# A recurrence kernel on one core: the low parts of the keys subtracted on VectorE instead of GpSimd

## The chip, the cores and the metric

One core of a Trainium2 chip. The metric is the device time of one execution in microseconds. The engines are named TensorE (PE, with its weight loads as PEld), VectorE (DVE), ScalarE (ACT), GpSimd (POOL) and SyncE (SP).

## The reference

One layer over a prompt of 2048 positions by 1024 features, and the same layer for 8 decode sequences of 4 positions. A pre-RMSNorm with shift and scale, one input projection of 1024 by 3072, then two groups of heads. Group A is a convolution of width 4, two block-diagonal gates and a linear recurrence over time. Group B, which the change concerns, is a recurrence with a forget gate:

```
f = lbh + (1.0 - lbh) * jax.nn.sigmoid(frh)
logf = jnp.log(jnp.maximum(f, F_MIN))
k = (1.0 - lbh) * jax.nn.sigmoid(-frh)
...
A = jnp.einsum('bthk,btshk,bshk->bhts', qc, dec, kc)
o = (jnp.einsum('bhts,bshv->bthv', A, vc)
     + jnp.einsum('bthk,bhkv->bthv', qc * jnp.exp(b), S))
```

Here dec is the product of the forget factors between position s and position t. Both groups are multiplied by SiLU gates and pass one output projection, a post-RMSNorm, a gate and the residual.

## The kernel before

**Tiling.** The prompt is cut into 8 bodies of 256 positions (`BODIES`, `T`). One body projects its columns, runs the recurrence of group B for two pairs of heads (p = 0 and p = 1), convolution and scan of group A for two pairs of channel blocks (p = 0 and 1), and multiplies the output projection of the body before. Nearly all large products are made of three: each f32 operand is held as a high and a low part of 16 bits, and `split3` (L429) multiplies high by high, high by low, and low by high.

**The level chain.** Inside a block of 128 positions the decay matrix is built without exponents, in levels l = 0 to 7. Level 0 is the diagonal. At level l the positions form blocks of m = 2^(l-1); queries of the odd blocks meet keys of the even blocks (`odd`, `even`), and both are then multiplied by products of the forget factors. Per half p and level:

- ScalarE, `heads` (L912, L916): rounds the even keys to `khi`, then the odd queries to `qhi`; for level 0 `k_head` (L904) and `q_out` (L899, L900) do it for all 512 columns. Level 1 uses the keys of level 0.
- GpSimd, `k_rest` (L1768 for level 0, L1772 for levels 2 to 7): `klo` = `kk` - `khi`.
- VectorE, `operands` (L1244, L1250): `qrl` or `qlo` = `qq` less its high part. `take` (L1278, L1286): copies the product of level l-2 from PSUM (`lev`) into `am` under a mask. `carry` (L1266, L1268, L1272): multiplies queries, keys and factors for the next level; the keys only once `klo` is there (`k_lo`).
- TensorE, `level` (L495 to L497): 12 small products into `lev`, once `q_lo`, `k_lo` and the take of level l-2 are there. Its own order is written out in `body`: the levels stand between halves of the projections.

**Order of the work.** Each engine has a queue written out by hand, with semaphores between them: `body` on TensorE (L582), ScalarE (L1026), VectorE (L1414) and GpSimd (L1775). On GpSimd, in the order of the queue before: `bounds(n, 0)` multiplies the keys and scales the forget gate (L1714, L1718); `k_rest(n, 0, 0)`; `h_save(n - 1, 1)` keeps the last state of the scan; `halo_in` sets the convolution's first columns (both are copies through L1707, as is `y_head`); then `k_rest` of levels 2 and 3; then `y_head(n - 1)`, which rounds 1024 columns of the body before for the output projection, and waits for `y_ok`, `u_ps` and `wo_lo`. `gated_i` (L1734) and `gated_a` (L1740) are products of group A. In the first body GpSimd also makes low parts of the output weights (`rest`, L1759), and VectorE those of the input weights (`rest`, L1396).

On VectorE a body begins with the scan of the body before (`recur`, L1360 to L1369), then `forget` (L1229), which waits for GpSimd's scaled gate, then the chain of p = 0. In between stand `y_rest` (L1224) behind levels 3 and 4 and `y_split` (L1373) behind level 5. In p = 1 the convolutions (`conv`, L1345, L1347) stand ahead of level 3 and behind level 6; `input_scale` (L1353, L1355) follows level 7, ScalarE's root and the next body's `hnh` depend on it, and `hn_rest` (L1389) makes `hnl`.

Of the kernel before, what the change touches and what calls it, by code (L numbers as in the profile page):

```python
# [37 lines left out]
ALU = mybir.AluOpType  # L38
# [21 lines left out]
LEVELS = 7  # L60
# [16 lines left out]
def build(nc, x_prompt, x_sample, state_rglru_h, state_rglru_conv, state_hgrn_S, c_prompt, c_sample, ada_w, ada_b,  # L77
          pre_norm_w, post_norm_w, w_in, conv_w, conv_b, rg_wa, rg_ba, rg_wx, rg_bx, rg_lambda, hg_lb_logits,
          hg_onorm_w, w_out, y_prompt, y_sample, h_prompt, conv_prompt, S_prompt, h_sample, conv_sample, S_sample):
    with ExitStack() as ctx:  # L80
# [37 lines left out]
        kk = sb("kk", [P, 2 * T])  # L118
# [5 lines left out]
        khi = [sb(f"khi{i}", [P, 2 * T], F16) for i in range(2)]  # L124
        klo = [sb(f"klo{i}", [P, 2 * T], BF16) for i in range(2)]
# [139 lines left out]
        def k_set(l):  # L265
            return max(l - 1, 0) % 2
# [4 lines left out]
        def even(t, l):  # L271
            return blocks(t, 1 << (l - 1))[:, :, 0, :]
# [925 lines left out]
        def _(dve):  # L1198
# [39 lines left out]
            def operands(n, p, l):  # L1238
# [9 lines left out]
                if l >= 2:  # L1248
                    level_done(n, p, l - 2)
                V.tensor_tensor(packed(qlo[l % 2][:, :], l), odd(qq[:, :], l), packed(qhi[l % 2][:, :], l), ALU.subtract)\  # L1250
                    .then_inc(q_lo.sem, 1)

            def carry(n, p, l):

                m = 1 << (l - 1)
                nb = 2 * T // (2 * m)
                j = LEVELS * p + l
                if l == 1:
                    dve.wait_ge(q_f.sem, q_f.at(n, p + 1))
                else:  # L1260
                    dve.wait_ge(q_upd.sem, q_upd.at(n, j - 1))
                    dve.wait_ge(g_upd.sem, g_upd.at(n, j - 1))
                dve.wait_ge(q_lo.sem, q_lo.at(n, p * (LEVELS + 1) + l + 1))
                g = products(m)
                qo, ke = odd(qq[:, :], l), even(kk[:, :], l)
                V.tensor_tensor(qo, qo, g[:, :, 0:1].to_broadcast([P, nb, m]), ALU.mult).then_inc(q_upd.sem, 1)  # L1266
                dve.wait_ge(k_lo.sem, k_lo.at(n, j))
                V.tensor_tensor(ke, ke, g[:, :, 1:2].to_broadcast([P, nb, m]), ALU.mult).then_inc(k_upd.sem, 1)  # L1268
                if p == 0 and l == LEVELS:
                    level_done(n, 0, LEVELS - 1)  # L1270
                o = goff(2 * m)
                V.tensor_tensor(gg[:, o:o + nb], g[:, :, 0], g[:, :, 1], ALU.mult).then_inc(g_upd.sem, 1)  # L1272
# [141 lines left out]
            def body(n, first, last_body):  # L1414
                def weights(*which):
                    if first:
                        for c in which:
                            rest(c)

                if not first:  # L1420
                    recur(n - 1, 1)
                weights(3)
                forget(n, 0)
                weights(4)
                operands(n, 0, 0)
                operands(n, 0, 1)
                carry(n, 0, 1)
                for l in range(2, LEVELS + 1):
                    operands(n, 0, l)
                    take(n, 0, l - 2)  # L1430
                    carry(n, 0, l)
                    if l in (2, 4, 6):
                        weights(5 + l // 2 - 1)
                    if not first and l in (3, 4):
                        y_rest(n - 1, l - 3)
                    if not first and l == 5:
                        y_split(n - 1)
                take(n, 0, LEVELS - 1)
                level_done(n, 0, LEVELS)
                if not first:  # L1440
                    if n == 1:
                        dve.wait_ge(gp_sb, 2)
                    m_out(n - 1, 0)
                take(n, 0, LEVELS)
                weights(8)
                if last_body:
                    dve.wait_ge(dv("xsq_d"), 2)
                    link(V.tensor_tensor(xssq[0:TD, 0:1], xssq[0:TD, 0:1], xssq[0:TD, 1:2], ALU.add))
                    rsqrt_steps(1, xssq[0:TD, 0:1], xrs[0:TD, :, 0:1], D, 0, dv("newt_xd"))
                    V.tensor_scalar(xin[0:TD, 0, :], xin[0:TD, 0, :], xrs[0:TD, 0, 0:1], None, ALU.mult).then_inc(dv("xn"), 1)  # L1450
                elif not first:
                    x_stats(n + 1)
                state(n, 0, 0)
                if not first:
                    m_out(n - 1, 1)
                state(n, 0, 1)
                if not (first or last_body):
                    x_scale(n + 1, 0, 1)
                rows(n, 0)
                weights(9)  # L1460
                if not first:
                    x_out(n - 1, 0)
                forget(n, 1)
                weights(10)
                operands(n, 1, 0)
                operands(n, 1, 1)
                carry(n, 1, 1)
                operands(n, 1, 2)
                take(n, 1, 0)
                carry(n, 1, 2)  # L1470
                if first:
                    dve.wait_ge(mod_ps, 6)
                    gate = by_chunk(aux[0], KT)
                    link(V.tensor_tensor(gpt[:, :, :], gate, adab[:, 2 * KT:3 * KT, :], ALU.add))
                    V.tensor_tensor(gpt[:, :, :], gpt[:, :, :], post, ALU.mult).then_inc(gate_ok, 1)
                conv(n, 0)
                for l in (3, 4):
                    operands(n, 1, l)
                    take(n, 1, l - 2)
                    carry(n, 1, l)  # L1480
                    if l == 3:
                        weights(11)
                if first:
                    x_stats(n + 1)
                    x_scale(n + 1, 0, 1)
                for l in range(5, LEVELS + 1):
                    operands(n, 1, l)
                    take(n, 1, l - 2)
                    carry(n, 1, l)
                    if l == 6:  # L1490
                        conv(n, 1)
                level_done(n, 1, LEVELS - 1)
                input_scale(n, 0)
                take(n, 1, LEVELS - 1)
                recur(n, 0)
                if not last_body:
                    hn_rest(n + 1, 0)
                else:
                    decode_in()
                level_done(n, 1, LEVELS)  # L1500
                if not last_body:
                    hn_rest(n + 1, 1)
                take(n, 1, LEVELS)
                if not last_body:
                    hn_rest(n + 1, 2)
                    hn_rest(n + 1, 3)
                if not first:
                    m_out(n - 1, 2)
                state(n, 1, 0)
                if not first:  # L1510
                    m_out(n - 1, 3)
                state(n, 1, 1)
                rows(n, 1)
                input_scale(n, 1)
                if not first:
                    x_out(n - 1, 1)
# [182 lines left out]
        def _(pool):  # L1699
# [60 lines left out]
                                           ALU.subtract)  # L1760
                last.then_inc(wo_lo, 1)

            def k_rest(n, p, l):

                pool.wait_ge(k_hi.sem, k_hi.at(n, LEVELS * p + max(l, 1)))
                if l == 0:
                    pool.wait_ge(k_ok.sem, k_ok.at(n, 2 * p + 2))
                    G.tensor_tensor(klo[0][:, :], kk[:, :], khi[0][:, :], ALU.subtract).then_inc(k_lo.sem, 1)  # L1768
                    return
                pool.wait_ge(k_upd.sem, k_upd.at(n, LEVELS * p + l - 1))  # L1770
                s = k_set(l)
                G.tensor_tensor(even(klo[s][:, :], l), even(kk[:, :], l), even(khi[s][:, :], l), ALU.subtract)\  # L1772
                    .then_inc(k_lo.sem, 1)

            def body(n, first):  # L1775
                bounds(n, 0)
                k_rest(n, 0, 0)
                if not first:
                    h_save(n - 1, 1)
                halo_in(n, 0)  # L1780
                for l in range(2, LEVELS + 1):
                    k_rest(n, 0, l)
                    if l == 3 and not first:
                        y_head(n - 1)
                bounds(n, 1)
                k_rest(n, 1, 0)
                k_rest(n, 1, 2)
                halo_save(n, 0)
                k_rest(n, 1, 3)
                k_rest(n, 1, 4)  # L1790
                halo_in(n, 1)
                k_rest(n, 1, 5)
                gated_i(n, 0)
                k_rest(n, 1, 6)
                halo_save(n, 1)
                gated_a(n, 0)
                if first:
                    rest(0)
                k_rest(n, 1, 7)
                h_save(n, 0)  # L1800
                if first:
                    rest(1)
                gated_i(n, 1)
                gated_a(n, 1)
                if first:
                    rest(2)
                    rest(3)
# [94 lines left out]
```

## Time and profile before

| | us |
|---|---|
| median of 3 runs | 954.21 (952.94 to 954.56) |
| profiled execution | 949.82 |
| its span, first to last instruction | 948.0 |
| TensorE busy | 883.1 |
| VectorE busy | 681.3 |
| ScalarE busy | 510.7 |
| GpSimd busy | 259.5 |

A row of the profile names line, engine, operation, the tile written and the tiles read, shapes and a count; then the busy time in us, the mean of one in ns, and the idle time of the engine just before such instructions with what ended most of it. A row of the timeline gives start and duration in us, counted from the first instruction, and in brackets the idle time before it and who ended it. A matmul's duration is longer than the step to the next one, since matmuls are pipelined: starts tell the pace.

### The profile page before, as it was taken

The page shows a single profiled execution, that of the slowest core. Times are in us where ns is not written, and L with a number is a line of the kernel's source. Part 1 is how long each engine was busy: PE and PEld are TensorE (multiplying, and loading weights), DVE is VectorE, ACT ScalarE, POOL GpSimd, SP SyncE. Part 2 cuts the span into 40 slices and gives each one's busy share as a digit, 9 for nine tenths or more (in the row PEclk, how much of TensorE's full clock was granted, in tenths as well). Part 3 has the DMA queues.
Part 4 walks back from the last instruction along what each step waited for, and adds up shares of the span by engine and source line. Part 5 has one row for each costly group of instructions (what it writes and reads, how often), then busy time and mean ns, then how long its engine had stood idle before and what let it go on. Part 6 is the DMA issues. An engine that isn't in the chain of part 4 may idle for free.

```text
span 948.0 us, 20981 instructions
## 1 busy us (share of the span) xinstructions
PE 883.1 (93%) x8178; PEld 650.4 (69%) x8235; DVE 681.3 (72%) x1791; ACT 510.7 (54%) x1057; POOL 259.5 (27%) x348
## 2 busy tenths in 40 slices
PE   5889948899999999999999999999999999999884
PEld 5648847468675877579666877588757966697742
DVE  3586795768677776867686877778686768587766
ACT  2665468434763367536753377436852575436531
POOL 6031345602242222313140224212241214032400
PEclk9999987999999999999999999999999999999997
DMA  9965111100110010100110011001010101010234
GB/s 364 386 255 209 46 45 45 67 2 24 46 68 1 24 46 24 45 4 21 45 68 1 24 46 67 2 23 46 20 49 1 47 1 53 2 46 1 73 107 139
DMA packets 21821, 61.19 MB, mean 65 GB/s; under 512 B 2844, under 2 KB 11888, under 8 KB 18140
## 3 DMA queue, kind: packets, MB, share of 16 engines
q1 hardware_dynamic: 21724, 59.86, 17.0%
q8 instruction: 65, 1.06, 0.5%
q14 instruction: 32, 0.26, 0.1%
HBM read 48.90 MB, written 10.95 MB: 63 GB/s over the span
## 4 chain that ended last, share of the span: by engine, by line
PE 53%; DVE 20%; ACT 14%; issue 8%; DMA 2%; POOL 2%; SPq 0%; DVEq 0%; ACTq 0%; POOLq 0%
PE ring L429 43%; DVE xc L1347 5%; DMA work<-in_ada_w_dram 2%; DVE qlo L1250 2%; DVE kk L1268 2%; ACT hnh L1000 2%; ACT okv L997 2%; DVE qq L1266 1%; PE okv L518 1%; ACT L972 1%; ACT aux L997 1%; ACT wih L1024 1%; PE okv L520 1%; PE okv L519 1%; DVE xc L1345 1%
## 5 line engine op out<-in xcount | busy, mean ns | idle before, releaser
L429 PE MATMUL ring<-hnh,wih 128*128 128x256 bf16 (+1 forms) x1152 | 288.9, 262 | 2.4 <-DVE hnl L1389 2.2
L429 PE MATMUL ring<-hnl,wih 128*128 128x256 f16 (+1 forms) x1152 | 288.8, 262 | 0.0
L429 PE MATMUL ring<-hnh,wil 128*128 128x256 bf16 (+1 forms) x1152 | 288.8, 262 | 0.0
L429 PE MATMUL ring<-woh,work 128*128 128x512 f16 x512 | 162.4, 379 | 1.3
L1772 POOL TENSOR_TENSOR klo<-kk,khi 128x256 bf16<-128x256 f32 x96 | 75.3, 784 | 227.6 <-ACT khi L912 227.2
L429 PEld LDWEIGHTS ring<-hnh,wih 128*128 128x128 f16 x1152 | 109.8, 98 | 15.4 <-DVE hnl L1389 2.8
L429 PEld LDWEIGHTS ring<-hnl,wih 128*128 128x128 f16 x1152 | 109.8, 98 | 11.9
L429 PEld LDWEIGHTS ring<-hnh,wil 128*128 128x128 bf16 x1152 | 109.8, 98 | 11.5
L1250 DVE TENSOR_TENSOR qlo<-qq,qhi 128x256 f16<-128x256 f32 x112 | 66.5, 593 | 67.1 <-ACT qhi L916 57.7
L912 ACT ACTIVATE khi<-kk 128x256 f16<-128x256 f32 x96 | 40.4, 421 | 115.3 <-DVE kk L1268 90.6
L429 PE MATMUL ring<-wih,hnh 128*128 128x512 f16 x256 | 97.1, 379 | 2.4 <-ACT kk L895 1.3
L429 PE MATMUL ring<-wih,hnl 128*128 128x512 f16 x256 | 97.0, 379 | 1.7
L429 PE MATMUL ring<-wol,work 128*128 128x512 bf16 x231 | 87.5, 379 | 0.0
L429 PEld LDWEIGHTS ring<-woh,work 128*128 128x128 bf16 (+1 forms) x512 | 50.2, 98 | 54.0 <-ACT sil L946 0.4
L429 PE MATMUL ring<-wil,hnh 128*128 128x512 bf16 x224 | 84.9, 379 | 0.0
L1714 POOL TENSOR_TENSOR kk<-kk,cols 128x256 f32<-128x256 f32 x32 | 24.3, 780 | 210.6 <-ACT kk L895 210.6
L916 ACT ACTIVATE qhi<-qq 128x256 bf16<-128x256 f32 x112 | 46.0, 411 | 39.6 <-DVE qq L1246 39.6
L922 ACT ACTIVATE ring<-ring 128x512 f32<-128x512 f32 x32 | 18.7, 584 | 90.3 <-DVE work L1317 90.3
L495 PE MATMUL lev<-qhi,khi 128*128 128x64 bf16 x448 | 51.2, 193 | 11.0 <-DVE am L1286 11.0
L1347 DVE SCALAR_TENSOR_TENSOR xc<-xa,par,xc 128x256 f32<-128x256 f32 x96 | 57.3, 637 | 1.7
L1317 DVE TENSOR_TENSOR work<-ring,gp 128x512 f32<-128x512 f32 x32 | 22.0, 689 | 49.5 <-PE ring L429 49.5
L1286 DVE COPY_PREDICATED am<-lmask,lev 128x256 f32<-128x256 uint8 (+1 forms) x112 | 56.9, 508 | 0.1
(356 smaller groups left out, 1905.2 us busy)
## 6 DMA issues: line engine op xcount, KB each, us to landing
xin<-in_x_prompt_dram SPq DMA_DIRECT2D x16, 512.0 KB, 3.6
work<-in_x_prompt_dram SPq DMA_DIRECT2D x16, 512.0 KB, 4.2
out_dram<-work SPq DMA_DIRECT2D x16, 512.0 KB, 2.6
work<-in_ada_w_dram SPq DMA_DIRECT2D x4, 1024.0 KB, 7.5
woh<-in_ada_w_dram SPq DMA_DIRECT2D x4, 1024.0 KB, 12.2
wol<-in_w_in_dram SPq DMA_DIRECT2D x4, 1024.0 KB, 13.5
work<-in_w_in_dram SPq DMA_DIRECT2D x4, 1024.0 KB, 10.1
woh<-in_w_in_dram SPq DMA_DIRECT2D x4, 1024.0 KB, 9.6
```

Of the source, the lines that this page charges most:

```text
L429: last = mm(out, a(k), b(k), start=start and k == ks[0] and j == 0, stop=stop and k == ks[-1] and j == 2)
L495: mm(o, kh[:, a], qh[:, b], start=True, stop=False)
L912: A(even(khi[k_set(l)][:, :], l), even(kk[:, :], l), ACT.Copy).then_inc(k_hi.sem, 1)
L916: A(packed(qhi[l % 2][:, :], l), odd(qq[:, :], l), ACT.Copy).then_inc(q_hi.sem, 1)
L997: A(bank[:, T * i:T * i + T], bank[:, T * i:T * i + T], ACT.Identity, scale=sc1[:, k, 0:1], bias=shf[:, k, 0:1]).then_inc(aff.sem, 1)
L1000: A(hnh[:, 2 * j:2 * j + 2, :], bank[:, :].rearrange("p (k t) -> p k t", k=2), ACT.Copy).then_inc(hn_hi.sem, 1)
L1250: V.tensor_tensor(packed(qlo[l % 2][:, :], l), odd(qq[:, :], l), packed(qhi[l % 2][:, :], l), ALU.subtract)\
L1286: V.copy_predicated(a[:, :, :, 1, :], msk, x).then_inc(amask.sem, 1)
L1317: V.tensor_tensor(mg[:, 512 * c:512 * c + 512], ring[c][:, :], gp[:, 512 * c:512 * c + 512], ALU.mult)\
L1347: V.scalar_tensor_tensor(xc[:, p, c, :], src, w, xc[:, p, c, :], ALU.mult, ALU.add).then_inc(cvc.sem, 1)
L1714: G.tensor_tensor(kk[:, cols], kk[:, cols], omlb[:, hd:hd + 1].to_broadcast([P, T]), ALU.mult)\
L1772: G.tensor_tensor(even(klo[s][:, :], l), even(kk[:, :], l), even(khi[s][:, :], l), ALU.subtract)\
```

## The change

`k_rest` moves from GpSimd's program to VectorE's, unchanged in what it computes. On VectorE it stands directly ahead of `operands` of its level, ahead of `operands(n, p, 0)` for level 0. Its wait for `k_ok` (the keys multiplied by GpSimd) goes; ScalarE's `khi`, for which it still waits, is made from the same keys. GpSimd keeps bounds, halos, states, gated products and output heads, in the old order without the subtractions.

```diff
@@ VectorE @@
+            def k_rest(n, p, l):
+                dve.wait_ge(k_hi.sem, k_hi.at(n, LEVELS * p + max(l, 1)))
+                if l == 0:
+                    V.tensor_tensor(klo[0][:, :], kk[:, :], khi[0][:, :], ALU.subtract).then_inc(k_lo.sem, 1)
+                    return
+                dve.wait_ge(k_upd.sem, k_upd.at(n, LEVELS * p + l - 1))
+                s = k_set(l)
+                V.tensor_tensor(even(klo[s][:, :], l), even(kk[:, :], l), even(khi[s][:, :], l), ALU.subtract)\
+                    .then_inc(k_lo.sem, 1)
...
                 forget(n, 0)
                 weights(4)
+                k_rest(n, 0, 0)
                 operands(n, 0, 0)
                 operands(n, 0, 1)
                 carry(n, 0, 1)
                 for l in range(2, LEVELS + 1):
+                    k_rest(n, 0, l)
                     operands(n, 0, l)
...
                 weights(10)
+                k_rest(n, 1, 0)
                 operands(n, 1, 0)
                 operands(n, 1, 1)
                 carry(n, 1, 1)
+                k_rest(n, 1, 2)
                 operands(n, 1, 2)
...
                 for l in (3, 4):
+                    k_rest(n, 1, l)
                     operands(n, 1, l)
...
                 for l in range(5, LEVELS + 1):
+                    k_rest(n, 1, l)
                     operands(n, 1, l)
@@ GpSimd @@
             def body(n, first):
                 bounds(n, 0)
-                k_rest(n, 0, 0)
                 if not first:
                     h_save(n - 1, 1)
                 halo_in(n, 0)
-                for l in range(2, LEVELS + 1):
-                    k_rest(n, 0, l)
-                    if l == 3 and not first:
-                        y_head(n - 1)
+                if not first:
+                    y_head(n - 1)
                 bounds(n, 1)
-                k_rest(n, 1, 0)
-                k_rest(n, 1, 2)
                 halo_save(n, 0)
-                k_rest(n, 1, 3)
-                k_rest(n, 1, 4)
                 halo_in(n, 1)
-                k_rest(n, 1, 5)
                 gated_i(n, 0)
-                k_rest(n, 1, 6)
                 halo_save(n, 1)
                 gated_a(n, 0)
                 if first:
                     rest(0)
-                k_rest(n, 1, 7)
                 h_save(n, 0)
```

## Rows read from the trace of the kernel before

**Rows 1.** The page: busy times of the engines, and the group of small subtractions.

```profile
PE 883.1 (93%) x8178; PEld 650.4 (69%) x8235; DVE 681.3 (72%) x1791; ACT 510.7 (54%) x1057; POOL 259.5 (27%) x348
...
L1772 POOL TENSOR_TENSOR klo<-kk,khi 128x256 bf16<-128x256 f32 x96 | 75.3, 784 | 227.6 <-ACT khi L912 227.2
```

**Rows 2.** Busy us by stage; then granted clock, DMA share, GB/s.

```profile
45.00:167.00 122.00, 101.11 (x933) 79.30 (x934) 89.41 (x175) 76.54 (x128) 46.01 (x45) 0.92 0.32 125
167.00:270.00 103.00, 98.89 (x825) 71.48 (x833) 73.19 (x195) 56.52 (x123) 28.64 (x36) 1.00 0.09 32
...
374.00:477.00 103.00, 102.00 (x857) 74.48 (x862) 76.53 (x201) 57.07 (x123) 26.66 (x33) 1.00 0.09 32
```

The columns of rows 2 are the stretch, its length, then PE, PEld, DVE, ACT and POOL.

**Rows 3.** TensorE's waits, 190 to 890 us, then 45 to 167: total, times, longest.

```profile
PE okv L518 <- DVE hnl L1389: 3.4, 6, 0.6
...
PE lev L495 <- DVE am L1286: 11.0, 4, 5.6
```

**Rows 4.** Timeline of GpSimd, body 3, p = 0.

```profile
379.26 1.15 POOL L1768 TENSOR_TENSOR klo<-kk,khi 128x512 bf16<-128x512 f32 x1
...
380.70 0.65 POOL L1707 TENSOR_TENSOR xa<-halo,stat 128x6 f32<-128x6 f32 x1
384.24 0.75 POOL L1772 TENSOR_TENSOR klo<-kk,khi 128x256 bf16<-128x256 f32 x1 [2.88 <-ACT khi L912]
...
387.82 2.07 POOL L1707 TENSOR_TENSOR work<-sil,stat 128x1024 bf16<-128x1024 f32 x1
```

**Rows 5.** Timeline of VectorE, body 3, p = 0.

```profile
379.32 1.37 DVE L1229 TENSOR_SCALAR ff<-ff 128x512 f32<-128x512 f32 x1 [0.47 <-POOL ff L1718]
380.61 0.68 DVE L1244 TENSOR_TENSOR qrl<-qq,qrh 128x512 f16<-128x512 f32 x1
...
382.39 0.43 DVE L1250 TENSOR_TENSOR qlo<-qq,qhi 128x256 f16<-128x256 f32 x1 [0.50 <-ACT qhi L916]
...
384.51 0.75 DVE L1250 TENSOR_TENSOR qlo<-qq,qhi 128x256 f16<-128x256 f32 x1 [0.49 <-ACT qhi L916]
...
385.80 0.41 DVE L1266 TENSOR_TENSOR qq<-qq,gg 128x256 f32<-128x256 f32 x1
...
388.59 1.59 DVE L1266 TENSOR_TENSOR qq<-qq,gg 128x256 f32<-128x256 f32 x1
...
398.68 0.41 DVE L1286 COPY_PREDICATED am<-lmask,lev 128x256 f32<-128x256 uint8 x1
```

**Rows 6.** VectorE's waits over the whole span: total, times, longest.

```profile
DVE qlo L1250 <- ACT qhi L916: 57.7, 70, 2.2
```

**Rows 7.** Timeline of TensorE: first product of levels 0 and 6, body 3, p = 0.

```profile
382.08 0.22 PE L495 MATMUL lev<-qrh,khi 128*128 128x128 bf16 x1
...
400.04 0.19 PE L495 MATMUL lev<-qhi,khi 128*128 128x64 bf16 x1
```

**Rows 8.** Timeline of body 3, p = 1, three engines.

```profile
426.11 0.69 DVE L1244 TENSOR_TENSOR qrl<-qq,qrh 128x512 f16<-128x512 f32 x1 [0.21 <-ACT qq L900]
...
429.93 0.22 PE L495 MATMUL lev<-qrh,khi 128*128 128x128 bf16 x1
...
448.13 3.82 DVE L1347 SCALAR_TENSOR_TENSOR xc<-xa,par,xc 128x256 f32<-128x256 f32 x6
...
449.08 0.74 POOL L1772 TENSOR_TENSOR klo<-kk,khi 128x256 bf16<-128x256 f32 x1
```

**Rows 9.** Line L1229 alone: shortest, median and longest in ns, first and last start.

```profile
L1229 DVE TENSOR_SCALAR ff<-ff x16: 414/1370/1375, 48.5 to 837.4; 128x512 f32<-128x512 f32 x16
```

**Rows 10.** Timeline of body 1, p = 0, three engines.

```profile
173.33 1.15 POOL L1768 TENSOR_TENSOR klo<-kk,khi 128x512 bf16<-128x512 f32 x1
...
174.68 0.68 DVE L1244 TENSOR_TENSOR qrl<-qq,qrh 128x512 f16<-128x512 f32 x1
...
175.46 0.22 PE L495 MATMUL lev<-qrh,khi 128*128 128x128 bf16 x1 [2.30 <-DVE qrl L1244]
```

**Rows 11.** Busy us by stage, columns as in rows 2, body 0.

```profile
135.00:140.00 5.00, 0.82 (x12) 0.66 (x12) 4.58 (x11) 1.79 (x2) 0.40 (x1) 0.50 0.61 210
```

More of the change, by code:

```diff
@@ L1761, in rest @@
                 last.then_inc(wo_lo, 1)
[L1763 to L1773, printed above, removed]
             def body(n, first):
                 bounds(n, 0)
-                k_rest(n, 0, 0)
                 if not first:
```

## The prediction

> **What bounds the kernel now.** I first read how full each engine is: TensorE is busy for 883.1 us of 948.0, VectorE for 681.3, GpSimd for 259.5 [rows 1]. The average hides two regimes, so next I read the busy times by stage. The first body (about 45 to 167 us) is slack: TensorE 101.11 of 122.00 us, with the granted clock below full; the middle bodies are not: 102.00 of 103.00 [rows 2]; after them comes the decode tail. Third, who waited for whom. Between 190 and 890 us TensorE's real waits are six of 0.6 us, all for `hnl`; in the first body it waited four times for the masked levels, 11.0 us [rows 3]. So in bodies 2 to 7 nothing that VectorE or GpSimd does costs time unless it arrives after TensorE wants it. The question for each moved instruction is therefore its margin to TensorE, and no busy share answers it. I take body 3 (about 374 to 477 us) as the pattern for 2 to 7.
>
> **What the change moves.** 112 subtractions (14 per body: one of 128x512 and six of 128x256 in each half p) leave GpSimd for VectorE; GpSimd took 784 ns for each of the 96 small ones [rows 1] and 1.15 us for a large one [rows 4]. On VectorE I price the large one as `qrl`, the same shape and operand kinds: 0.68 us, of which the next instruction hides 0.07 [rows 5]; the small one as an undisturbed `qlo` or L1266: 0.41 to 0.43. That is 16 x 0.61 + 96 x 0.41 = 49 us more VectorE work, 6 us in a body where 76.53 of 103.00 is used [rows 2]. No DMA moves and SP's queue is untouched. The new wait (VectorE on ScalarE's `khi`) has `qlo`, the take and the three products of the level queued behind it, and TensorE's next level and ScalarE's next `khi` behind those.
>
> **The chain of one level.** ScalarE rounds `khi`, then `qhi`; VectorE waits for `qhi` 70 times, 57.7 us in all [rows 6]. The subtraction needs only `khi`, so its first third of a microsecond falls into that wait. And `qlo` is faster without a neighbour: at 382.39, alone, it takes 0.43 us; at 384.51, beside GpSimd's subtraction (384.24 to 384.99), 0.75 [rows 4, 5]. In a level where VectorE waits, GpSimd's presence cost 0.3 and the new instruction costs 0.1 to 0.2 beyond the wait: nil, or 0.2 us gained. In a level where it doesn't wait (3 to 5 of p = 0, where `y_rest` and `y_split` fill in) it costs 0.41 less 0.27. The tightest place there is level 6: its mask is copied by 399.09 and TensorE starts at 400.04 [rows 5, 7], a margin of 0.95, and ScalarE's SiLU work ahead of `khi` takes up most of what VectorE was late. I cost the small subtractions at nothing in bodies 2 to 7; without these covers they would cost up to 12 x 0.41 = 5 us a body.
>
> **Half p = 1.** The large subtraction falls ahead of `qrl`, which already waits for ScalarE until 426.11, and VectorE gains there since GpSimd no longer holds the port; TensorE needs `qrl` only at 429.93 [rows 8]. At level 6 the new instruction waits for GpSimd's gated product like `qlo` did and makes the level 0.27 us later. The convolution behind it (3.82 us for six, some 0.45 each when undisturbed) was held twice: by GpSimd's squares, and that anchor stays, and by its level-7 subtraction at 449.08, 0.4 us, which goes [rows 8]. The level-7 subtraction adds 0.41 back. `input_scale`, on which the 0.6 us waits hang, stays where it is: 0, between -0.3 and +0.3 a body.
>
> **Where it costs: level 0 of p = 0.** GpSimd's order was bounds, large subtraction, `h_save`, `halo_in`, then a pause for `khi` of level 2, and `y_head` only behind level 3, at 387.82 for 2.07 us [rows 4]. Take the subtractions out and nothing stands between `halo_in` and `y_head`: its waits (`y_ok`, `u_ps` of the body before) are long fulfilled. So `y_head` starts some 7 us sooner, in the stretch in which VectorE has to make `qrl` for level 0. What `y_head` does to a VectorE operation with two SBUF inputs is in rows 5: L1266 beside it took 1.59 us instead of 0.41 and ended 0.29 after it, 0.13 less than its own time. `forget`, with one input, took 1.37 beside the large subtraction (until 380.41) against 0.414 alone, and also ended 0.28 after it [rows 5, 9]. The two engines take turns: `halo_in`, issued at 380.70 during `qrl`, ended 0.06 behind `qrl` [rows 4, 5].
> The sum for body 3, from where the large subtraction began, 379.26 (the bounds ahead of it are unchanged): `h_save` and `forget` 0.6 (379.9; before 380.69); `halo_in` and the large subtraction 0.7 (380.6); `y_head`, waiting by then, 1.85 (from 2.07, of which 0.27 was its wait for `qlo`; 382.4); the blocked `qrl` ends 0.68 - 0.13 = 0.55 later, 382.95. If `y_head` gets in ahead of the subtraction the end is the same, for all of them are in series. Before, `qrl` ended at 381.29 and TensorE started level 0 at 382.08 unhindered [rows 5, 7]. In body 1, where it did wait, it started 0.10 after `qrl` [rows 10]. So level 0 starts at 383.05 instead of 382.08: 1.0 us lost in each of bodies 2 to 7, 6.0 us. `y_head`'s hold of level 3 goes, but nobody was waiting there. Level 1 follows at 382.95 + 0.61 for the product, 0.5 for `qhi` and 0.5 for `qlo`, 384.6, and TensorE asks for it 2.99 us behind level 0 (six levels from 382.08 to 400.04 [rows 7]), at 386.0: enough margin, and the same holds behind it.
> **Body 1** has no margin: GpSimd's large subtraction begins at 173.33 and TensorE waits for `qrl` until 175.46 [rows 10]. The same 3.69 us (382.95 less 379.26) give `qrl` at 177.02, level 0 at 177.12: 1.7 us.
> **Body 0** has no `y_head`. The large subtractions stand before `qrl` and add 0.6 where TensorE waits; the small ones go from GpSimd, where they were locked behind the weight splits, to VectorE, about 0.1 to 0.4 each side; the last wait of 5.6 us hangs on VectorE and GpSimd taking turns, and changes by 0.0 to 0.3. Net 0.2 us, between -2 and +2.
> Tail: unchanged. **Sum:** 0.2 + 1.7 + 6.0 = 7.9 us. The profiled execution took 949.82 us (span 948.0) and would take 957.7; the median of the three runs is 954.21, 0.5% above it, so I forecast 954.2 + 7.9 = 962 us.
> Ends of the unknown term (whether and how long `y_head` delays `qrl`): nothing, if it comes behind; and 2.07 + 0.69, with nothing returned by `forget`, less 0.69 of margin = 2.1 us in bodies 2 to 7 and 2.8 in body 1, which gives 970. I take 1.0 since each piece has a row of its own kind.
>
> **A rule against this.** The rows show GpSimd holding up operations on VectorE and the reverse, by turns [rows 4, 5]. The Trainium skill says in "SBUF — State Buffer", Who interferes with whom, that VectorE's second port pair is GpSimd's only one, an exclusive lock for a whole instruction, whoever is first. By that rule the 94 us of GpSimd subtractions were never really beside VectorE's work, and bringing them home should cost nothing and free the port: the sum would be zero or a small gain. It is right about the levels, but it also governs `y_head`.
>
> **Rivals.** (a) *`y_head` loses the race*: VectorE goes through the large subtraction and `qrl` back to back, `qrl` ends near 381.4 and `y_head` falls on L1246 and level 1, with margins of 0.4 to 0.7 left. For it: `qrl` follows its predecessor at once, and `y_head` has three waits to pass. Against: in every body GpSimd's pending instruction got its turn. Then 954.4 us, no change. (b) *The freed port wins*, the other side: as (a), and the convolution and `input_scale` end earlier, so that the six waits of 0.6 vanish (3.4 us) and body 0's waits shrink by 1: 954.2 - 4.4 = 950 us. Its place is `input_scale` of p = 0, and it decides if that starts 0.3 us or more earlier against TensorE; against it stands the anchor of the squares. (c) *The clock*: around the first body's wait of 5.6 us TensorE's clock was granted at 0.50, that is 1.2 GHz [rows 11]; the body's mean of 0.92 over 122 us makes some 20 us at that level [rows 2]. The wait in body 1 grows from 2.3 to 4 us. A like episode there, with TensorE the bound, would cost 5 to 10 more: 969 us. Against: around the old wait of 2.3 us it stayed at 1.00 [rows 2]. That the change does not do what it says can be left out: the instructions move in the diff.
>
> **How the numbers follow.** Forecast as summed, 957 to 967: 0.70. (a) 0.12, (b) 0.09, (c) 0.09. A measurement of this kernel can tell about 0.2%, 1.9 us, from no change. Slower: 0.70 + 0.09 = 0.79; within: 0.12; faster: 0.09. The range 954.5 to 968 holds the forecast's 0.70, half of (a) and half of (c), 0.80; it leaves out (b).
>
> **What would show it.** `y_head` beginning within 1.5 us of the bounds' end in every body; one long VectorE operation (about 2.4 us) beside it, `qrl` or the large subtraction; a new TensorE wait of 0.8 to 1.2 us on L495 in bodies 2 to 7, named with L1244, and about 4 us in body 1; `qlo` near 0.42 us in the mean instead of 0.593; VectorE busy 700 to 725 us. I am wrong if level 0 starts unhindered, or if new waits stand at levels 2 to 7 (then VectorE's added work was not covered).

## The result and the profile after

The changed kernel takes 957.51 us (median of 6, 954.78 to 958.79) against 953.58 us before (median of 6, 950.93 to 954.56): a ratio of 1.0043, 95% interval 1.0023 to 1.0063. A second measurement, beside the experiments below, gave 1.0031 (1.0019 to 1.0043). So it is slower, by 3 to 4 us; 8 were forecast. The profiled executions are further apart than the medians (span 956.7 against 948.0), and single runs of one kernel lie up to 4 us apart. I therefore compare medians, and inside the traces the step from one body to the next, taken between the `forget` instructions of p = 0 in bodies 2 and 7: 276.01 and 792.55 before, 280.69 and 799.22 after, by five: 103.31 us a body before, **103.70** after.

The page of the changed kernel, on the lines that answer to [rows 1], with the groups of the moved subtraction and of `qlo`:

```profile
PE 894.6 (94%) x8235; PEld 654.3 (68%) x8235; DVE 686.9 (72%) x1903; ACT 511.2 (53%) x1057; POOL 165.7 (17%) x236
...
L1261 DVE TENSOR_TENSOR klo<-kk,khi 128x256 bf16<-128x256 f32 x96 | 44.2, 461 | 36.5 <-ACT khi L912 36.5
...
L1250 DVE TENSOR_TENSOR qlo<-qq,qhi 128x256 f16<-128x256 f32 x112 | 46.9, 419 | 13.3 <-ACT qhi L916 8.0
```

GpSimd has lost its 94 us, but VectorE, with 112 instructions more, is busier by only 5.6 us: a good part of what it showed as busy before was time in which it was held up. `qlo` fell from 593 to 419 ns in the mean. TensorE's waits between 190 and 895 us, as total, times and longest, against the first line of [rows 3]:

```profile
PE lev L495 <- issue: 3.0, 6, 0.5
PE okv L518 <- DVE hnl L1400: 1.9, 6, 0.3
```

A new wait of 0.5 us stands in each of bodies 2 to 7, at level 0, and the old one of 0.6 is down to 0.3. The profile names no engine for the new wait ("issue"). Where the new one comes from is to be seen in the timelines of body 3, p = 0, in the changed kernel. GpSimd, against [rows 4]:

```profile
384.33 0.19 POOL L1724 TENSOR_TENSOR cols<-xc,stat 128x2 f32<-128x2 f32 x1
384.48 0.40 POOL L1724 TENSOR_TENSOR xa<-halo,stat 128x6 f32<-128x6 f32 x1
384.85 2.33 POOL L1724 TENSOR_TENSOR work<-sil,stat 128x1024 bf16<-128x1024 f32 x1
```

VectorE, against [rows 5]:

```profile
384.39 0.43 DVE L1229 TENSOR_SCALAR ff<-ff 128x512 f32<-128x512 f32 x1 [0.46 <-POOL ff L1735]
384.74 0.69 DVE L1257 TENSOR_TENSOR klo<-kk,khi 128x512 bf16<-128x512 f32 x1
385.35 2.38 DVE L1244 TENSOR_TENSOR qrl<-qq,qrh 128x512 f16<-128x512 f32 x1
387.64 0.68 DVE L1246 TENSOR_TENSOR qq<-qq,ff 128x512 f32<-128x512 f32 x1
```

TensorE, against [rows 7]:

```profile
387.82 0.22 PE L495 MATMUL lev<-qrh,khi 128*128 128x128 bf16 x1 [0.49 <-issue]
```

`y_head` starts 0.52 us behind the bounds' end instead of some 8.5 us, waits for the large subtraction (until 385.43), works until 387.18, and `qrl`, issued at 385.35, needs 2.38 us instead of 0.68 and ends 0.55 behind it. TensorE starts 0.09 after that. In body 1, three engines on one timeline, against [rows 10]:

```profile
175.97 2.33 POOL L1724 TENSOR_TENSOR work<-sil,stat 128x1024 bf16<-128x1024 f32 x1
...
176.47 2.38 DVE L1244 TENSOR_TENSOR qrl<-qq,qrh 128x512 f16<-128x512 f32 x1
...
178.94 0.27 PE L495 MATMUL lev<-qrh,khi 128*128 128x128 bf16 x1 [3.65 <-DVE qrl L1244]
```

The wait of 2.30 us has become 3.65. Together that is 6 x 0.40 + 1.35 = 3.7 us, which is of the size of the measured 3 to 4. A stretch at half clock in body 1 of this trace costs some 1.5 us more there; the last section weighs it.

The place behind p = 1 gained. VectorE there, against [rows 8]:

```profile
453.74 3.37 DVE L1358 SCALAR_TENSOR_TENSOR xc<-xa,par,xc 128x256 f32<-128x256 f32 x6
457.03 0.42 DVE L1261 TENSOR_TENSOR klo<-kk,khi 128x256 bf16<-128x256 f32 x1
...
458.77 0.68 DVE L1364 SCALAR_TENSOR_TENSOR rr<-xc,rr 128x512 f32<-128x512 f32 x1
```

GpSimd's squares of the same body in the changed kernel, then the squares and VectorE's `input_scale` in the kernel before:

```profile
453.41 1.19 POOL L1757 TENSOR_TENSOR xc<-aa 128x512 f32<-128x512 f32 x1 [1.71 <-ACT aa L983]
```

```profile
447.98 1.04 POOL L1740 TENSOR_TENSOR xc<-aa 128x512 f32<-128x512 f32 x1 [0.90 <-ACT aa L983]
```

```profile
453.27 0.69 DVE L1353 SCALAR_TENSOR_TENSOR rr<-xc,rr 128x512 f32<-128x512 f32 x1
```

`input_scale` starts 70.95 us behind TensorE's level 0 of the same body (458.77 less 387.82); before it was 71.19 (453.27 less 382.08). GpSimd's squares, which I had taken for a fixed anchor, are sooner as well: 65.59 us (453.41) against 65.90 (447.98).

### The profile page after: what moved, and what is told of

The parts are those of the page before. It is cut to its first block, busy times and chain, and to the rows that moved or that the text cites. A ratio compares the mean times of both kernels' runs of the same rounds, so it can differ in the third digit from the quotient of the medians.

```text
span 956.7 us, 21022 instructions
## 1 busy us (share of the span) xinstructions
PE 894.6 (94%) x8235; PEld 654.3 (68%) x8235; DVE 686.9 (72%) x1903; ACT 511.2 (53%) x1057; POOL 165.7 (17%) x236
## 4 chain that ended last, share of the span: by engine, by line
PE 56%; DVE 18%; ACT 12%; issue 8%; DMA 2%; POOL 2%; SPq 1%; DVEq 0%; ACTq 0%; POOLq 0%
PE ring L429 46%; DVE xc L1358 5%; DMA work<-in_ada_w_dram 2%; DVE qlo L1250 2%; ACT hnh L1000 2%; DVE kk L1279 2%; PE okv L518 2%; DVE qq L1277 2%; ACT okv L997 2%; PE okv L520 1%; PE okv L519 1%; ACT aux L997 1%; DVE xc L1356 1%; POOL wol L1776 1%; PE lev L495 1%
## 5 line engine op out<-in xcount | busy, mean ns | idle before, releaser
L429 PE MATMUL ring<-wol,work 128*128 128x512 bf16 x256 | 97.6, 381 | 0.0
L429 PE MATMUL ring<-wil,hnh 128*128 128x512 bf16 x256 | 97.3, 380 | 0.0
L1261 DVE TENSOR_TENSOR klo<-kk,khi 128x256 bf16<-128x256 f32 x96 | 44.2, 461 | 36.5 <-ACT khi L912 36.5
L1250 DVE TENSOR_TENSOR qlo<-qq,qhi 128x256 f16<-128x256 f32 x112 | 46.9, 419 | 13.3 <-ACT qhi L916 8.0
L495 PEld LDWEIGHTS lev<-qhi,khi 128*128 128x128 f16 x448 | 41.6, 98 | 18.5 <-DVE am L1297 10.7
```

The costliest lines, as they stand in the source:

```text
L429: last = mm(out, a(k), b(k), start=start and k == ks[0] and j == 0, stop=stop and k == ks[-1] and j == 2)
L495: mm(o, kh[:, a], qh[:, b], start=True, stop=False)
L1261: V.tensor_tensor(even(klo[s][:, :], l), even(kk[:, :], l), even(khi[s][:, :], l), ALU.subtract)\
```

## The experiments

Theory A: the loss is `y_head` alone, which takes the port that VectorE needs for `qrl`. Theory B: the large subtraction on VectorE is by itself too much ahead of level 0. For each kernel the table has the ratio to the kernel before, measured on the same chip, and from its one trace the step per body (as above) and three waits of TensorE: at level 0 in bodies 2 to 7, for `hnl` (as in body 3), and at level 0 of body 1. Only e3 and e6 have an `hnl` wait far from the others of its trace, the first: 0.69 and 0.78 us.

| kernel | median us | ratio (95%) | us per body | level 0 / `hnl` / body 1 |
|---|---|---|---|---|
| before | 953.6 | 1 | 103.31 | 0 / 0.56 / 2.30 |
| changed, first | 957.5 | 1.0043 (1.0023 to 1.0063) | 103.70 | 0.49 / 0.31 / 3.65 |
| changed, again | 956.6 | 1.0031 (1.0019 to 1.0043) | 103.76 | 0.50 / 0.35 / 3.66 |
| e1, `y_head` held | 950.6 | 0.9977 (0.9965 to 0.9989) | 103.07 | 0 / 0.33 / 1.95 |
| e2, behind `qrl` | 950.2 | 0.9973 (0.9961 to 0.9984) | 103.07 | 0 / 0.34 / 1.95 |
| e3, large one back | 951.3 | 0.9983 (0.9971 to 0.9994) | 103.09 | 0 / 0.34 / 2.30 |
| e4, before, `y_head` early | 952.0 | 0.9992 (0.9979 to 1.0005) | 103.32 | 0 / 0.57 / 2.30 |
| e5, p = 1 back | 951.5 | 0.9983 (0.9968 to 0.9998) | 103.29 | 0 / 0.56 / 1.95 |
| e6, level 7 back | 950.2 | 0.9969 (0.9954 to 0.9983) | 103.15 | 0 / 0.40 / 1.96 |
| e7, levels 3 to 5 back | 951.8 | 0.9988 (0.9974 to 1.0001) | 103.37 | 0 / 0.63 / 1.96 |
| e8, `y_head` twice | 959.7 | 1.0066 (1.0049 to 1.0084) | 103.73 | 0.50 / 0.33 / 3.65 |
| e9, in four quarters | 952.0 | 0.9982 (0.9966 to 0.9997) | 103.12 | 0 / 0.36 / 2.39 |

**The changed kernel again.** No edit.

> The changed kernel once more, on the chip of the next three, for a second measure of the whole effect and of its spread. The traces give 0.40 us for each of bodies 2 to 7 (103.71 against 103.31) and 1.3 us for body 1's longer wait, 3.7 us together: a ratio of 1.003 to 1.005. If the changed profile's extra stretches at half clock belong to the change, 1.007 or more.

1.0031: nearer to the traces' 3.7 us than to the 1.007 of the other case. Its trace and the first both show half clock for a few us at level 0 of body 1; see the last section.

**e1: `y_head` held in its old place.**

```diff
                 if not first:
+                    pool.wait_ge(k_lo.sem, k_lo.at(n, 3))
                     y_head(n - 1)
```

> The changed kernel with one wait more: GpSimd starts y_head only once VectorE has made klo of level 3 (its old place). Theory A (the loss is y_head's read of SBUF in front of qrl): the wait of TensorE on level 0 in bodies 2 to 7 goes (0.65 us each: 0.49 shown and 0.16 of modelled matmul end), that of body 1 falls from 3.65 to about 2.3 us, and the gain behind p = 1 stays: 103.05 us from one y_head to the next instead of 103.69, about 952 us in all, 0.994 to 0.996 of the changed kernel and a little under the kernel before. Theory B (the large subtraction on VectorE is itself too much ahead of level 0): 103.5 or more per body, 956 us.

VectorE and then GpSimd of e1, body 3:

```profile
383.05 0.68 DVE L1244 TENSOR_TENSOR qrl<-qq,qrh 128x512 f16<-128x512 f32 x1
```

```profile
389.72 2.01 POOL L1724 TENSOR_TENSOR work<-sil,stat 128x1024 bf16<-128x1024 f32 x1 [7.12 <-DVE klo L1261]
```

Theory A: 103.07 us a body against 103.05 expected, and `qrl` takes its own 0.68 us again. The one wait wins 0.63 us a body and 1.7 us in body 1. That body's wait is 1.95 us and not the 2.3 expected: with the large subtraction on VectorE, `forget` is no longer held by it. What is left of the change is a gain: e1 beats the kernel before by 0.11 to 0.35%. B is out.

**e2: `y_head` directly behind `qrl`.**

```diff
                 if not first:
+                    pool.wait_ge(q_lo.sem, q_lo.at(n, 1))
                     y_head(n - 1)
```

> As the changed kernel, but y_head waits only for qrl. Theory A: the product L1246 is already issued when y_head starts, so y_head runs mostly in VectorE's 0.5 us wait for qhi and makes qlo of level 1 about 1.3 us late, inside its margin: 103.05 us per body, about 952 us. Rival (the place behind qrl has too little margin too): TensorE waits at level 1 or 2 instead, 103.3 to 103.6 us per body, 954 to 956 us.

VectorE of e2 in body 3:

```profile
380.95 0.68 DVE L1244 TENSOR_TENSOR qrl<-qq,qrh 128x512 f16<-128x512 f32 x1
381.55 0.68 DVE L1246 TENSOR_TENSOR qq<-qq,ff 128x512 f32<-128x512 f32 x1
382.74 1.53 DVE L1250 TENSOR_TENSOR qlo<-qq,qhi 128x256 f16<-128x256 f32 x1 [0.50 <-ACT qhi L916]
```

`y_head` (381.71 to 383.98 in that trace) falls into the 0.5 us in which VectorE waits for `qhi`, and makes `qlo` of level 1 1.1 us late, for which nobody waits. It starts some 1.2 us later than in the changed kernel, counted from the end of the bounds; this place decides, not the early hour as such.

**e3: the large subtraction of p = 0 back on GpSimd.** The definition of `k_rest` stands there again too, as in e5 to e7, and is not shown.

```diff
@@ VectorE @@
-                k_rest(n, 0, 0)
@@ GpSimd @@
                 bounds(n, 0)
+                k_rest(n, 0, 0)
```

> As the changed kernel, but the large subtraction of p = 0 is back on GpSimd between bounds and h_save; the small ones and those of p = 1 stay on VectorE, y_head stays directly behind halo_in. Theory A: qrl ends before y_head gets the port, level 0 waits for nothing in bodies 2 to 7, 103.05 us per body, about 952 us. If y_head costs a wait wherever it stands early (rival), 103.4 or more per body and 955 us.

103.09: with one GpSimd instruction more ahead of it, `y_head` comes one turn later, behind `qrl`. Only body 1 keeps its old 2.30 us, since `forget` is held up again.

**e4: the kernel before with `y_head` early.**

```diff
                 halo_in(n, 0)
+                if not first:
+                    y_head(n - 1)
                 for l in range(2, LEVELS + 1):
                     k_rest(n, 0, l)
-                    if l == 3 and not first:
-                        y_head(n - 1)
```

> The kernel before with one line moved: y_head directly behind halo_in, all subtractions still on GpSimd. Theory A: no loss, since the large subtraction still lets qrl through first: 103.31 us per body and 953.6 us, a ratio of 0.998 to 1.002. If the early place alone were the cause: 103.9 us per body and 957 us.

103.32 and no change. So neither half of the edit costs anything by itself: e3 and e4 have `y_head` early, e1 and e2 have the large subtraction on VectorE, and only both together lose.

**e8 and e9: how long is VectorE held?** e8 repeats the copy of `y_head`, behind a semaphore of the first; e9 cuts it into four.

```diff
@@ e8 @@
-                copy(yh[:, 0:CT, :], sil[:, :, :]).then_inc(yh_ok.sem, 1)
+                copy(yh[:, 0:CT, :], sil[:, :, :]).then_inc(yh_one, 1)
+                pool.wait_ge(yh_one, n + 1)
+                copy(yh[:, 0:CT, :], sil[:, :, :]).then_inc(yh_ok.sem, 1)
@@ e9 @@
-                copy(yh[:, 0:CT, :], sil[:, :, :]).then_inc(yh_ok.sem, 1)
+                for c in range(CT):
+                    last = copy(yh[:, c, :], sil[:, c, :])
+                last.then_inc(yh_ok.sem, 1)
```

> As the changed kernel, but y_head is done twice (a second copy of the same 1024 columns, behind the first's semaphore). If the engines take turns, the second copy comes behind qrl and holds L1246 for about 1.9 us: level 0 is as late as before (a wait of 0.49 us), level 1 is late by up to 1 us, 103.7 to 104.8 us per body. If GpSimd keeps the port as long as it has work, qrl waits for both and level 0 is 1.9 us later still: 105.6 us per body and 970 us.

> As the changed kernel, y_head in its early place, but cut into four copies of 256 columns. If a VectorE instruction waits only for the one GpSimd instruction that holds the port, qrl is held for about 0.6 us instead of 1.7 and ends before TensorE wants it: no wait on level 0 in bodies 2 to 7, 103.07 us per body, about 951 us. If the four run as one: 103.7 us per body and 957 us.

VectorE of e8, body 3:

```profile
382.74 2.38 DVE L1245 TENSOR_TENSOR qrl<-qq,qrh 128x512 f16<-128x512 f32 x1
385.04 2.38 DVE L1247 TENSOR_TENSOR qq<-qq,ff 128x512 f32<-128x512 f32 x1
```

VectorE and then GpSimd of e9, body 3:

```profile
381.38 1.10 DVE L1244 TENSOR_TENSOR qrl<-qq,qrh 128x512 f16<-128x512 f32 x1
382.40 1.10 DVE L1246 TENSOR_TENSOR qq<-qq,ff 128x512 f32<-128x512 f32 x1
384.00 0.82 DVE L1250 TENSOR_TENSOR qlo<-qq,qhi 128x256 f16<-128x256 f32 x1 [0.50 <-ACT qhi L916]
```

```profile
380.88 3.66 POOL L1724 TENSOR_TENSOR work<-sil,stat 128x256 bf16<-128x256 f32 x4
```

One instruction at a time: the second copy in e8 holds the next VectorE instruction, not `qrl`, and the step per body is 103.73. By itself that leaves open whether the short pause between the copies, at the semaphore, let `qrl` in; e9 has no semaphore between its copies, and VectorE has its turn there too. In e9 each of three instructions in a row is held by one quarter, 0.4 us each, `qrl` ends in time, and the level 0 wait is gone without `y_head` having moved. e8's median is some 3 us above the changed kernel's. That belongs to the decode tail: VectorE waits 2.15 us for the last body's `y_head` there instead of 0.18, and from `forget` of body 7 to the end its trace takes 160.4 us, those of the changed kernel 157.5 and 156.7.

**e5, e6, e7: where the gain of 0.25 us a body comes from.** All three are e1 with subtractions of p = 1 back on GpSimd, in their old places: e5 those of levels 2 to 7, e6 level 7 alone, e7 levels 3 to 5. The edit of e6:

```diff
@@ VectorE @@
                 for l in range(5, LEVELS + 1):
-                    k_rest(n, 1, l)
+                    if l < LEVELS:
+                        k_rest(n, 1, l)
@@ GpSimd @@
                 if first:
                     rest(0)
+                k_rest(n, 1, 7)
                 h_save(n, 0)
```

> As e1 (y_head held), but the six small subtractions of p = 1 back on GpSimd, in their old places. If the 0.24 us that each body gained behind p = 1 comes from them: 103.31 us per body, the wait for hnl at 0.56 again, and 1.5 us more than e1. If it came from p = 0 or the large subtraction: 103.07 as in e1.

> As e1, with only the level-7 subtraction of p = 1 back on GpSimd. Theory C (the gain starts at level 4, whose faster qlo lets ScalarE and so GpSimd's squares start 0.3 us sooner): the convolution is held 0.4 longer but VectorE has 0.41 less to do behind it, 103.07 us per body, wait for hnl 0.3. Theory D (the gain is the hold that level 7 put on the convolution): 103.31 and 0.56.

> As e1, with the subtractions of levels 3, 4 and 5 of p = 1 back on GpSimd, 2, 6 and 7 on VectorE. Theory C: the squares start at their old time against TensorE, 103.31 us per body, wait for hnl 0.56. Theory D: 103.07 and 0.3.

Theory C: level 4's faster `qlo` lets ScalarE, and so GpSimd's squares, start sooner. Theory D: the convolution is no longer held by the level-7 subtraction. The ratios of the three overlap, so only their traces tell them apart. e5: 103.29 and 0.56, so the gain belongs to these six. e7 loses it all and a little more (103.37 and 0.63), e6 a third (103.15 and 0.40; by C alone 103.07), so C holds and D accounts for the smaller part. The two losses do not simply add up to e5's. The link, in e7 (TensorE's level 0, then GpSimd's squares, then VectorE's `input_scale`):

```profile
386.27 0.22 PE L495 MATMUL lev<-qrh,khi 128*128 128x128 bf16 x1
```

```profile
452.17 1.20 POOL L1757 TENSOR_TENSOR xc<-aa 128x512 f32<-128x512 f32 x1 [1.71 <-ACT aa L983]
```

```profile
457.54 0.68 DVE L1364 SCALAR_TENSOR_TENSOR rr<-xc,rr 128x512 f32<-128x512 f32 x1
```

Squares at 65.90 us and `input_scale` at 71.27 behind level 0, as before the change; e6 has 65.61 (448.01 less 382.40) and 71.05 (453.45). Undisturbed `qlo` ends level 4 sooner (57.29 us behind level 0 in the changed kernel, 57.58 before), ScalarE starts the gates sooner (60.63 against 60.93), and the exponentials and the squares follow. In e6, level 7 on GpSimd holds the convolution again (3.79 us for six instead of 3.37); not all of it comes back from VectorE's shorter list.

## Why the prediction was wrong

The direction was right, and so was the mechanism of the loss; its size was not, and a gain was left out: 8 us forecast, 3 to 4 measured. The steps that failed are the term of level 0 and the zero for half p = 1.

- **What bounds the kernel, and margins instead of busy shares**: right. None of the 72 small subtractions of p = 0 and p = 1 in bodies 2 to 7 made TensorE wait.
- **Level 0 of p = 0**, the step that carried the forecast: each link is there (e1 to e4), but its term was mis-sized, 0.97 us forecast, 0.65 measured (0.49 of it shown as the new wait; level 0 starts 8.53 us behind ScalarE's `kk` instead of 7.88). The sum from the end of the bounds to the end of `qrl` was 3.69 us and came to 3.39. Two surplus pieces were of one kind: I let the two small copies hold VectorE, 0.15 us for `h_save` and 0.1 for `halo_in`. They did not hold it measurably: `forget` took 0.43, the large subtraction 0.69, their own times. The rest is `y_head`, 1.75 us instead of 1.85. Against a margin of 0.7, an error of 0.3 in a chain of 3.7 is a third of the answer.
- **Half p = 1**: put at 0, within 0.3 either way; it gave back 0.25 us. The failed assumption was that the squares are an anchor. They hang on ScalarE, which hangs on VectorE's levels 4 and 5, and these became faster, as my own price for a level (0.2 us gained where VectorE waits) said; I did not carry that gain on to the next engine.
- **Body 1**: 1.7 us forecast, 1.35 measured, the same 0.3 us.
- Sum of these: 6 x (0.32 + 0.25) + 0.35 = 3.8 us of the 4 to 5 missing. **Body 0** can't be read that finely: over the traces it lasts from 121.8 to 124.4 us (between first `kk` of bodies 0 and 1), mostly by how long the clock was low.
- **VectorE busy** 700 to 725 us: it was 686.9. I added the new work and forgot to take off all that the holds had cost.
- **The signs** named in advance: `y_head` within 1.5 us of the bounds' end, `qrl` at 2.4 us, `qlo` at 0.42 and some 4 us in body 1 (3.65) came; the new wait in bodies 2 to 7 is 0.5 us, below the 0.8 to 1.2 named, and the profile does not put it down to L1244.
- **The rule** of the Trainium skill that VectorE's second port pair is GpSimd's only one and is held for a whole instruction ("SBUF — State Buffer", Who interferes with whom): e8 and e9 agree, one VectorE instruction held for one GpSimd instruction, by 1.7 us for 1024 columns and 0.4 for 256. Its other consequence, that the move home should pay, holds once `y_head` is out of the way: e1 and e2 are faster than the kernel before.
- **Rivals**: (a), `y_head` losing the race, did not happen; it is what e2 and e3 make happen. Their result was (b)'s sign and not (a)'s: with no wait at level 0 the freed port wins 2.7 us (e2) and 1.6 us (e3). I had split into two cases what is one. (c) is below.

## What to carry to other kernels

Taking instructions out of a queue also moves everything behind them; look for the longest one that now starts early, and what it shares with an engine that is in a hurry. Here one wait (e1, e2) or a cut into four (e9) turns a loss of 0.4% into a gain of 0.2 to 0.3%. Where the margin is of the size of the delay, price small neighbours by a row in which they stand beside the same kind of work, and carry gains through the waiting engines as far as losses.

## What the runs showed of the hardware

- Copies of 2 or 6 columns on GpSimd beside VectorE's work (0.19 and 0.40 us) cost VectorE nothing measurable (`forget` 0.43, the large subtraction 0.69 us), where a copy of 256 columns costs 0.4 (e9) and one of 1024 costs 1.7 us. In each turn the held instruction was credited with a start it did not use, so busy times of both engines contain waiting: VectorE's 5.6 us for 112 instructions more.
- TensorE's clock in body 1. Busy us by stage as in [rows 2], in the changed kernel and then in e5:

```profile
175.00:185.00 10.00, 6.35 (x43) 3.53 (x42) 8.01 (x15) 4.84 (x14) 3.29 (x4) 0.83 0.35 134
```

```profile
175.00:185.00 10.00, 8.87 (x71) 4.82 (x72) 8.89 (x20) 5.24 (x14) 2.01 (x1) 1.00 0.25 99
```

A mean of 0.83 over 10 us is 3.4 us at 1.2 GHz, in which TensorE loses half of its pace. In the changed kernel the step from `forget` of body 1 to that of body 2 is 105.18 us, before it was 102.62: the longer wait adds 1.35 us and the gain behind p = 1 takes off 0.25, so some 1.5 of these 2.56 us are left for the clock. So a short version of rival (c) did occur in this execution. All three traces with a wait of 3.65 us (the changed kernel twice, and e8) have such a stretch, but so have e1, e2, e7 (1.95) and e9 (2.39), while the kernel before, e3, e4 (2.30), e5 and e6 (1.95) have none. The longer wait is therefore not shown to be its cause; what decides it stays open. This stretch is part of why the two profiled spans lie 8.7 us apart and the medians 3.9; body 0, 2.2 us longer in that trace, is another part.
- The clock and the spread of single runs. Of the 79 executions of the kernel before that were measured beside the experiments, the 12 with a mean granted clock of 0.977 took 954.6 us in the median, the 11 with 0.982 took 951.5. In the second measurement of the change both kernels have a median clock of 0.979, so the clock accounts for little of the 3.4 us between them there.
